# Attention scores in batches of four key blocks, with the rotary products in the halves of the TensorE array

## The edit

The rotary keys stand in both halves of the 128 rows, in place of rows of zeros, and a tile `W1` holds the rotary queries of a pair of heads a second time with the halves exchanged, written by DMA (`other`). A step `scores` does four key blocks: four products over 128 rows, then four over 64 rows that alternate between rows 0-63 and 64-127. It runs one batch ahead. The outputs are turned by a DMA transpose. Banks: five for scores, two for outputs, one for pieces; probabilities have eight slots for full blocks instead of three. Head 0 starts with the pieces of its first query tile and some of the second; the others come between its blocks.

```diff
-    for name, ids in (("mb", range(6)), ("nb", (6, 7)), ("s", (0, 1, 2)), ("o", (3, 4, 5)), ("m7", (6, 7))):
+    for name, ids in (("mb", range(6)), ("nb", (6, 7)), ("s", range(5)), ("o", (5, 6)), ("m7", (7,))):
...
     put(("blank", 0))
-    for i, p in enumerate(head_pieces(0)):
+    for i, p in enumerate(first_pieces(0)):
         put(p)
         fill(lat, i)
+    put(("other", 0, 0), *lat[5])
     put(("blank", 1))
...
+    put(("qx", 0, 1), ("qn", 0, 1), ("qp", 0, 1), ("other", 0, 1))
+    for tt, slots in ((1, (4, 4, 1, 4, 3)), (2, (4, 5, 9, 6, 11)), (3, (13, 14, 21, 15, 23))):
+        for i, p in zip(slots, first_pieces(tt)):
+            if tt > 1 or p[0] in ("kn", "vh"):
+                first.setdefault(i, []).append(p)
...
+    put(("scores",) + batches[0])
+    for n, (hd, qt, b) in enumerate(batches):
...
+            put(("scores",) + batches[n + 1])
+            if hd % 2 and hd + 1 < NHEAD and batches[n + 1] == (hd, 2, 0):
+                put(("other", (hd + 1) // 2, 0), ("other", (hd + 1) // 2, 1))
+        for kb in range(4 * b, 4 * b + 4):
+            i = 4 * n + kb % 4
+            if hd == 0:
+                put(*first.get(i, ()))
+            while pieces and (i - start) * n_pieces >= (n_pieces - len(pieces)) * (34 if hd else 17):
+                put(pieces.pop(0))
+            put(("pv", hd, qt, kb))
+            if kb == 4 * qt + 1:
+                put(("even", hd, qt, 0))
+            elif kb == 4 * qt + 3:
+                put(("even", hd, qt, 1))
+                put(("turn", hd, qt))
...
         def flat_out(hd, qt, qb=0, n=4):
-            return E.at(8 * K + ((hd * NTT + qt) % 2) * K + qb * 256, n * 128)
+            return sq.at(qt * K + qb * 256, n * 128)
...
-            p_slot[st] = n_full % 3 if d < 0 else 3 + d
+            p_slot[st] = n_full % 8 if d < 0 else 8 + d
...
+                elif kind == "scores":
+                    _, hd, qt, b = st
+                    some = [("score", hd, qt, kb) for kb in range(4 * b, 4 * b + 4)]
+                    first_col = [128 * r if b == qt else 0 for r in range(4)]
+                    pe.wait_ge(*dve_done.at(("read", ("kn", hd, b))))
+                    pe.wait_ge(*dve_done.at(("read", ("qn", hd, qt))))
+                    for r, c0 in enumerate(first_col):
+                        bank_free(some[r])
+                        q.matmul(bank(some[r], c0), HB(hd, 1, (4 * b + r) * 128, 128), HB(hd, 0, qt * TT + c0, TT - c0),
+                                 start=True, stop=False)
...
+                    pe.wait_ge(*other_in[qt].at((hd // 2, 1)))
+                    for r, c0 in enumerate(first_col):
+                        p0 = 64 * (r % 2)
+                        q.matmul(bank(some[r], c0), krope((4 * b + r) * 128, 128, p0),
+                                 qrope_half(hd, qt * TT + c0, TT - c0, p0), start=False, stop=True).then_inc(
+                                     *pe_done.up(some[r]))
...
-                elif kind == "turn":
-                    _, hd, qt = st
-                    bank_free(st)
-                    for qb in range(4):
-                        pe.wait_ge(*dve_done.at(("read", ("o", hd, qt, qb // 2))))
-                        ins = q.matmul(bank(st, qb * 128, (qb + 1) * 128), flat_out(hd, qt, qb, 1), ident,
-                                       start=True, stop=True)
-                    ins.then_inc(*pe_done.up(st))
...
+                elif kind == "other":
+                    _, pair, tt = st
+                    sp.wait_ge(*dve_done.at(("read", ("qp", pair, tt))))
+                    if pair:
+                        sp.wait_ge(*pe_done.at(("score", 2 * pair - 1, tt, 4 * tt + 3)))
+                    for r in range(2):
+                        q.dma_start(out=other(tt * TT, TT, 64 * r), in_=qrope_half(2 * pair + 1 - r, tt * TT, TT, 64 - 64 * r)
+                                    ).then_inc(*other_in[tt].up((pair, r), 16))
+                elif kind == "turn":
+                    _, hd, qt = st
+                    for half in range(2):
+                        sp.wait_ge(*dve_done.at(("read", ("o", hd, qt, half))))
+                    if hd >= 6:
+                        sp.wait_ge(*dve_done.at(("read", ("qx", 3, 3))))
+                    q.dma_start_transpose(out=As(hd, qt).rearrange("p (b n) -> p b n", b=4),
+                                          in_=flat_out(hd, qt)).then_inc(*turned[qt].up((hd, qt), 16))
```

More of the change, by code:

```diff
@@ L132, in put @@
                 bk.take("mb", st)
-            elif kind in ("qx", "qn", "kn", "qp", "vh", "turn"):
+            elif kind in ("qx", "qn", "kn", "qp", "vh"):
                 bk.take(ring["main"], st)
-            elif kind == "score":
-                bk.take("s", st)
+            elif kind == "scores":
+                for r in range(4):
+                    bk.take("s", ("score", st[1], st[2], 4 * st[3] + r))
             elif kind == "pv" and st[3] == 0:
@@ L288, in head_pieces @@
             some = [(kind, hd, tt) for kind in ("qn", "kn", "vh")]
-            if hd == 0:
-                some = [("qx", 0, tt)] + some[:2] + [("qp", 0, tt)] + some[2:]
-            elif pair < NHEAD // 2 and tt // 2 == (hd + 1) % 2:
+            if pair < NHEAD // 2 and tt // 2 == (hd + 1) % 2:
                 some = [("qx", pair, tt)] + some[:2] + [("qp", pair, tt)] + some[2:]
             out += some
+        if hd == 1:
+            out.sort(key=lambda p: p[0] in ("qx", "qp"))
         if hd + 2 < NHEAD:
@@ L298, in head_pieces, with first_pieces @@
         return out
+    def first_pieces(tt):
+        return [(kind, 0, tt) for kind in ("qx", "qn", "kn", "qp", "vh")]
     put(("blank", 0))
-    for i, p in enumerate(head_pieces(0)):
+    for i, p in enumerate(first_pieces(0)):
         put(p)
         fill(lat, i)
+    put(("other", 0, 0), *lat[5])
     put(("blank", 1))
-    blocks = [(hd, qt, kb) for hd in range(NHEAD) for qt in range(NTT) for kb in range(4 * qt + 4)]
+    first = {}
     ring["main"] = "m7"
[L307 to L313, removed]
+    put(("qx", 0, 1), ("qn", 0, 1), ("qp", 0, 1), ("other", 0, 1))
[3 more added lines that the diff above has]
+                first.setdefault(i, []).append(p)
+            if tt > 1 and p[0] == "qp":
+                first[i].append(("other", 0, tt))
+    first[24] = [("wa", "uq", 2), ("wa", "qr", 2)]
+    batches = [(hd, qt, b) for hd in range(NHEAD) for qt in range(NTT) for b in range(qt + 1)]
+    pieces = []
+    put(("scores",) + batches[0])
+    for n, (hd, qt, b) in enumerate(batches):
+        if qt == 0:
             pieces = head_pieces(hd + 1) if hd + 1 < NHEAD else []
-            start, n_pieces = i, len(pieces)
+            start, n_pieces = 4 * n + (0 if hd else 18), len(pieces)
             if hd == NHEAD - 1:
@@ L318, in plan @@
                 put(*[("wup", 1, j) for j in range(3)])
-        if i + look < len(blocks):
-            if blocks[i + look][0] != hd:
+        if n + 1 < len(batches):
+            if batches[n + 1][0] != hd:
                 put(*pieces)
                 pieces = []
[L323 to L334, removed]
+            put(("scores",) + batches[n + 1])
[13 more added lines that the diff above has]
+                put(("turn", hd, qt))
+                if hd % 2 and hd + 1 < NHEAD and qt == 3:
+                    put(("other", (hd + 1) // 2, 2), ("other", (hd + 1) // 2, 3))
     proj_stage("w_o", "n3")
@@ L420, in build_once @@
         cos_moved = [signal("cos_moved_%d" % t) for t in range(NTT)]
-        kr_moved = signal("kr_moved")
+        other_in = [signal("other_in_%d" % t) for t in range(NTT)]
         wo_in = [signal("wo_in_%d" % i) for i in range(8)]
+        turned = [signal("turned_%d" % i) for i in range(NTT)]
         out_done = signal("out_done")
@@ L492, in qrope, with krope, other, qrope_half @@
             return B.at((pair % 2) * HSLOT + 8 * K + 32 * VW + 2 * lo, n)
-        def krope(hd, lo, n):
-            return W1.at(2 * lo, n) if hd % 2 else W2.at(8 * K + 2 * lo, n)
+        def krope(lo, n, p0):
+            return W2.at(8 * K + 2 * lo, n, BF16, p0, p0 + 64)
+        def other(lo, n, p0):
+            return W1.at(2 * lo, n, BF16, p0, p0 + 64)
+        def qrope_half(hd, lo, n, p0):
+            if (hd % 2) * 64 != p0:
+                return other(lo, n, p0)
+            return B.at(((hd // 2) % 2) * HSLOT + 8 * K + 32 * VW + 2 * lo, n, BF16, p0, p0 + 64)
         def ckv(c, tt):
@@ L523, in flat_out @@
         def flat_out(hd, qt, qb=0, n=4):
-            return E.at(8 * K + ((hd * NTT + qt) % 2) * K + qb * 256, n * 128)
+            return sq.at(qt * K + qb * 256, n * 128)
         def pt(i):
-            return E.at(i * K, TT)
+            return E.at((0, 1, 2, 3, 4, 5, 14, 15, 6, 7, 8, 9)[i] * K, TT)
         def nsrc(nm, c, n=1):
@@ L615, in tensor @@
                             src = As(k, tt)
-                            pe.wait_ge(*dve_done.at(("read", ("turn", k, tt))))
+                            pe.wait_ge(*turned[tt].at((k, tt)))
```

(29 more changed lines are left out.)

## The computation

```python
c_q = rms_norm(h @ w_dq, q_latent_norm)
q = (c_q @ w_uq).reshape(b, s, 8, 128 + 64)          # s = 2048
q_nope, q_rope = q[..., :128], rope(q[..., 128:], positions)
# k_nope, v per head from the shared latent; k_rope (64 wide) is one for all heads
sc = (einsum('bqhd,bkhd->bhqk', q_nope, k_nope)
      + einsum('bqhr,bkr->bhqk', q_rope, k_rope)) * scale
# masked block-causally in chunks of 64 frames
p = softmax(sc)
o = einsum('bhqk,bkhd->bqhd', p, v)
return o.reshape(b, s, 1024) @ w_o
```

## Baseline

| | before |
|---|---|
| three runs, us | 1604.92, 1606.6, 1706.94 |
| profiled execution, us | 1604.59 |
| its span, us | 1603.1 |
| TensorE busy over the span | 1542.7 us (96%) |
| VectorE busy | 1117.1 us (70%) |
| ScalarE busy | 564.8 us (35%) |
| TensorE in the chain that ended last | 87% |

### Its profile

The page is one execution under the profiler, slowest core; times in us unless marked ns, Lnnn a source line. Parts: engine busy times, 40 slices in busy tenths (PEclk is TensorE's granted clock), DMA queues, the critical chain, the costliest instruction groups (busy, mean ns, idle before and its releaser), DMA issues.

```text
span 1603.1 us, 23801 instructions; the slowest of 8 cores (1599.1 to 1603.1 us)
## 1 busy us (share of the span) xinstructions
PE 1542.7 (96%) x8216; PEld 740.8 (46%) x8216; DVE 1117.1 (70%) x1907; ACT 564.8 (35%) x1013; POOL 86.3 (5%) x117
## 2 busy tenths in 40 slices
PE   4999999999999999999899999999999999999996
PEld 1444444444444444444366666644334444444442
DVE  2786656787778987776666566446677777777777
ACT  2211123322222222254556666743332222222243
POOL 0000000030300000000000000100000000000000
PEclk9999999999999999999999999999999999999998
DMA  9621313231313131202100000320421313131105
GB/s 183 165 40 20 59 40 54 40 73 27 53 27 60 33 54 21 39 1 34 37 9 7 4 4 4 50 44 11 69 29 25 53 27 53 27 53 27 27 1 210
DMA packets 30052, 71.91 MB, mean 45 GB/s; under 512 B 2096, under 2 KB 3888, under 8 KB 28912
## 3 DMA queue, kind: packets, MB, share of 16 engines
q0 software_dynamic: 25600, 47.45, 18.4%
q1 hardware_dynamic: 4336, 22.94, 4.2%
HBM read 107.61 MB, written 8.39 MB: 72 GB/s over the span
## 4 chain that ended last, share of the span: by engine, by line
PE 87%; DVE 6%; DMA 3%; issue 2%; ACT 1%; DVEq 0%; SPq 0%; ACTq 0%; POOLq 0%
PE ps L626 32%; PE ps L641 18%; PE ps L600 9%; PE ps L617 7%; PE ps L728 4%; PE ps L710 4%; PE ps L712 4%; PE ps L656 3%; PE ps L589 2%; PE ps L677 2%; DMA sb_W<-w_in 2%; DMA sb_h<-xT 1%; DVE sb_B L929 1%; DVE sb_E L918 1%; PE ps L695 1%
## 5 line engine op out<-in xcount | busy, mean ns | idle before, releaser
L626 PE MATMUL ps<-sb_A,sb_W 128*128 128x512 bf16 x2816 | 635.6, 380 | 5.7 <-DVE sb_A L865 3.3
L626 PEld LDWEIGHTS ps<-sb_A,sb_W 128*128 128x128 bf16 x2816 | 274.4, 98 | 345.0 <-issue 20.0
L641 PE MATMUL ps<-sb_B,sb_W 128*128 128x512 bf16 x1408 | 330.2, 379 | 3.7 <-DVE sb_B L929 3.7
L847 DVE TENSOR_TENSOR sb_h<-ps,sb_h 128x512 f32<-128x512 f32 x384 | 258.8, 687 | 67.5 <-PE ps L617 47.7
L789 ACT ACTIVATE sb_E<-sb_E,sb_cst 128x512 f32<-128x512 f32 x176 | 127.1, 722 | 421.2 <-DVE sb_E L921 421.1
L641 PEld LDWEIGHTS ps<-sb_B,sb_W 128*128 128x128 bf16 x1408 | 137.5, 98 | 170.7 <-issue 5.6
L915 DVE TENSOR_SCALAR sb_E<-sb_Dg,sb_cst 128x512 f32<-128x512 f32 x176 | 86.4, 491 | 155.3 <-ACT sb_Dg L785 155.1
L600 PE MATMUL ps<-sb_A,sb_W 128*128 128x512 bf16 x768 | 172.0, 386 | 10.3 <-DMA sb_W<-w_in 10.3
L785 ACT COPY sb_Dg<-ps 128x512 f32<-128x512 f32 x176 | 102.2, 581 | 174.8 <-PE ps L626 174.6
L918 DVE SCALAR_TENSOR_TENSOR sb_E<-sb_Dg,sb_cst,sb_E 128x512 f32<-128x512 f32 x176 | 132.5, 753 | 19.5 <-DVE sb_E L915 1.4
L921 DVE SCALAR_TENSOR_TENSOR sb_E<-sb_Dg,sb_cst,sb_E 128x512 f32<-128x512 f32 x176 | 132.8, 754 | 18.7 <-DVE sb_E L918 0.5
(11 more groups left out here) (94 smaller groups left out, 1069.4 us busy)
## 6 DMA issues: line engine op xcount, KB each, us to landing
sb_W<-w_up POOLq DMA_DIRECT2D x44, 512.0 KB, 5.3
sb_W<-w_down POOLq DMA_DIRECT2D x10, 1024.0 KB, 10.1
sb_W<-w_in POOLq DMA_DIRECT2D x8, 768.0 KB, 9.4
sb_h<-xT SPq DMA_DIRECT2D x3, 2048.0 KB, 12.0
outT<-sb_h SPq DMA_DIRECT2D x3, 2048.0 KB, 6.3
sb_h<-xT SPq DMA_DIRECT2D x4, 512.0 KB, 9.5
sb_W<-w_out POOLq DMA_DIRECT2D x1, 2048.0 KB, 15.2
sb_W<-w_o POOLq DMA_DIRECT2D x8, 256.0 KB, 9.1
```

The lines of the kernel that those rows point to most:

```text
L626: ins = q.matmul(bank(st), wv[:, k, half, :], As(k, tt), start=(k == 0), stop=(k == 7))
L641: ins = q.matmul(bank(st), dn_slot(gi)[:, j - GROUPS[gi][0], oc * 128:(oc + 1) * 128], ab(j, tt), start=((gi, j) == todo[0]), stop=((gi, j ...
L847: q.tensor_tensor(out=H(oc, tt), in0=bank(product), in1=H(oc, tt), op=ALU.add).then_inc(*dve_done.up(("read", product)))
```

## Forecast, written ahead of the run

In the attention stage, about 800 to 1053 us, TensorE was taken as the bound: 27.5 + 7 + 5 - 16 - 6, about 18 us less than 1606, so 1588 us; it predicted 1586 us, range 1566 to 1610.

## On the chip

The edit cost 2.6% of the run time.

The changed kernel takes 1647.0 us (median of four runs, 1646.64 to 1648.67) against 1606.8 us (median of four): ratio 1.0255, 95% interval 1.0241 to 1.0269, so 2.5% slower. The profiled execution's span is 1645.2 us, against 1603.1. (Times are medians of all runs, which the disturbed ones move by at most 1.2 us; the ratios leave these out: of the kernel before the runs at 1642.15 and 1706.94 us, and of any kernel those above 1750 us.)

What follows compares the result with a forecast made beforehand.

Steps and rivals of the forecast that it cites:

- 6 us for scarce banks and ScalarE: Attention batches: one projection bank, two output banks instead of three and four exponentials per batch would cost 6 us.
- 5 us to be gained at the start: Before 800 us, TensorE idle 5.7 of 20 us: starting head 0 with one query tile should return about 5 us.
- the single bank of the next head's projections: Attention: projections share one bank; part of a 6 us cost, or a 20 us stall in the slower case.
- Its way to end slower, 1640 us: Attention: halves do not overlap, changes cost 26 us, bank stalls 20 us, less 12; chance 0.07 slower by over 2%.
- The rotary halves: Attention: the 320 rotary products, run two at once in the array's halves, save 27.5 of about 58 us.
- 160 changes of mode: Attention, 80 batches: switching between whole and halved array costs 0.1 us each, 16 us; full tail 26 us.
- Turning by DMA: Attention: 128 turning matmuls of 128 columns go from TensorE to the DMA queue, saving about 7 us.

## Afterwards

### Why the prediction was wrong

The forecast was 1586 us, 18 to 20 us faster; the kernel became 40 us slower. Two terms of its sum failed: 6 us for scarce banks and ScalarE, far too small, and 5 us to be gained at the start, which became a loss. (The late start of a matmul, below, is the time since the start of the one before it, less that one's columns at 2.4 GHz.)

- **The main cause: the single bank of the next head's projections.** The prediction named it, and with two output banks and ScalarE's exponentials took 6 us for all three. Giving the projections two banks, with nothing else changed but one bank less for scores, brought 1647.0 us down to 1617.1 us: 30 us of the 40. The projections' late starts fell from 66.4 to 20.5 us (10.6 before the change). The other two, the output banks and ScalarE, show as 11.0 us more of late starts at the plain score products and 3.7 at the values' products; a lower clock at the start of the stage is part of these, and no run took them apart.
- **Why so large.** A projection's bank is free again 1.54 us after its first matmul (two matmuls at 0.21 us, VectorE's copy of 0.69 us, and the signals), so 1.1 us of other work must separate two projections. The plan still asks for one projection about every two key blocks, but in a batch the blocks that surround them are four bare products with values of 0.22 us, since the scores of all four have gone ahead; between single blocks each had 0.43 us of scores beside it. The batching pushed the projections together just where their second bank was taken. Either alone costs less: batches with two banks for the projections took 1617.1 us, and the kernel before with one bank for projections and turning took 1634.4 us, both in place of 1608.2; of the latter loss about 12 us are the projections' and 15 us the turning's. The prediction saw the bank and the batch, each by itself, and did not set the cycle of the bank against the distance. Its way to end slower, 1640 us, came near by luck: of its three causes, halves that do not overlap and changes of mode at 26 us did not occur, and the stall at the single bank was larger than its 20 us.
- **The rotary halves: right.** 27.5 us were forecast for the pairs; the gaps between rotary products show 25.5 us. 16 us were forecast for 160 changes of mode; late starts into and out of the rotary products are 14.6 us, and 4.3 us more at projections right behind them, 2.3 us of the sum being a wait for a DMA. With the rotary products over the whole array and all else as changed, the kernel took 1655.4 us, 8.4 us more. So the halves are worth about 8 us net in this kernel.
- **Turning by DMA: right.** 12 us left TensorE (6.8 us of columns, 5.1 us of late starts); no matmul of the output projection waited for a transpose.
- **The start: wrong, and not small.** Beginning with one query tile was to return 5 us. The first score product did start 6 us earlier (798.5 in place of 804.7 us). But the first head's other projections then stood between its blocks, with those of the next head packed twice as close as later on, and its last value product ended at 862.4 in place of 838.1 us: 24 of the 43 us by which the stage grew. With two banks for the projections it ended at 848.4 us, so about 14 of these 24 us belong to the single bank; what makes up the other 10 no run took apart. From 780 to 800 us TensorE was busy 11.0 us, where it had been 14.3: the second tile's projections now come at once and wait for VectorE (one wait of 6.0 us). The mean granted clock was 0.83 in this window and 0.93 from 800 to 850 us (0.91 and 1.00 before).

With two banks for the projections the change still ends 0.6% above the kernel before. By the late starts that is the projections (10 us above before: 4 us of changes of mode right ahead of them, the rest mainly in the first head), ScalarE and output banks (scores and values 28 us above, with one score bank less), and the other changes of mode (12 us), which outweigh the 25.6 us of the pairs, the 5 us of late turning and the 6.8 us of its columns. How these divide was read from the trace and not tried by runs of their own. That the bank is not the whole of it shows in the last head, which has no projections beside it: it took 23.7 us in the changed kernel, only 0.7 us less than before, and 27.0 us where one of the five score banks was given away.

### What to carry to other kernels

For each PSUM bank, set its whole cycle (matmuls, signal, copy, signal) against the work that the order puts between two users; a share of busy time does not show it. Grouping like work into batches lengthens some distances and shortens others: recount those of every small stream that is threaded through it. And count banks as a budget: pairing matmuls here was worth about 8 us, while giving the projections their second bank back was worth 30.

### What the runs showed of the hardware

- Two products over 64 rows each, in the two halves of the array and into two banks, started within 10 ns of each other; two pairs of 512 columns started 0.23 us apart, where four single products take 0.86 us. The price was about 0.1 us at each change between whole and halved array (median lateness 0.10 us into the halves and out of them, 80 of each).
- A DMA transpose of 128 by 512 bf16 from SBUF to SBUF landed 2.5 us after its issue (median of 32; one took 16.1).
- Waits at the start of the stage and a lower clock came together. Behind an idle stretch of 5.96 us the granted clock is 0.50, the lower of the two levels (1.2 GHz), from 796 to 800 us, a mean of 0.68 from 800 to 805 and 1.00 from 805 to 810. It is 0.50 again from 837.4 to 840.8 and from 854.5 to 857.9 us, behind stretches with many waits, most of them of the projections for their bank: TensorE was busy 17.3 of the 28 us from 810 to 838 us and 2.6 of the 5 us from 850 to 855 us. Windows of the kernel after, and three matmuls of 512 columns on either side of the stretch in its timeline, 0.81 and 1.44 us long:

```profile
786.00:790.00 4.00, 1.90 (x14) 1.00 (x14) 3.90 (x11) 2.40 (x5) 0.00 (x0) 1.00 0.28 67
...
796.00:800.00 4.00, 3.06 (x10) 0.86 (x10) 1.38 (x2) 0.00 (x0) 0.00 (x0) 0.50 0.00 0
800.00:805.00 5.00, 4.51 (x23) 1.34 (x19) 0.49 (x1) 3.27 (x12) 0.00 (x0) 0.68 0.11 26
805.00:810.00 5.00, 3.37 (x28) 1.82 (x29) 3.55 (x10) 2.04 (x9) 0.00 (x0) 1.00 0.13 26
```

```profile
789.00 0.81 PE L704 MATMUL ps<-sb_W 128*128 128x512 bf16 x3
795.77 1.44 PE L704 MATMUL ps<-sb_W 128*128 128x512 bf16 x3 [5.96 <-DVE sb_E L1013]
```
